# The state part's step list of a hybrid encoder layer, with its transposes and products at other places

### What is the reference?

```python
def ssd_chunked(x, dt, a, bmat, cmat, init):
    ...
    cb = jnp.einsum('bclgn,bcsgn->bcgls', cc, bc)
    y_diag = jnp.einsum('bcgls,bcgrls,bcsgrp->bclgrp', cb, ldec, xd)
    decay_st = jnp.exp(a_cs[..., -1:] - a_cs)
    st = jnp.einsum('bcsgn,bcgrs,bcsgrp->bcgrpn', bc, decay_st, xd)
    chunk_dec = jnp.exp(a_cs[..., -1])
    def step(carry, inp):
        s_c, d_c = inp
        return carry * d_c[..., None, None] + s_c, carry
    ...
    y_off = jnp.einsum('bclgn,bcgrpn,bcgrl->bclgrp', cc, prev, jnp.exp(a_cs))
    y = (y_diag + y_off)
    ...
def ssm_branch(...):
    ...
    y = y + d_skip * xs
    y = y * silu(z)                                    # the gated output
    yg = y.reshape(b, L, SSM_GROUPS, D_SSM // SSM_GROUPS)
    yg = yg * lax.rsqrt(jnp.mean(yg * yg, axis=-1, keepdims=True) + EPS)
```

### What was edited?

The list of one state window gets other places. `s1` of every tile but the fifth stands earlier, `s2` of every tile later, `s2q` later, `s3` four places and `s4` two places later. The order of the steps on VectorE stays. No step is added or taken out.

```diff
--- before.py
+++ after.py
@@ -187,13 +187,13 @@
     within = {
         0: some(conv_steps(g, 2, 0, (None, None, None, 1, 3, 6)) + conv_steps(g, 3, 0, (7, 10, 14, 18, 22, None))) + ((20, ("prep", g)),),
         1: some(conv_steps(g, 3, 0, (None,) * 5 + (6,))) + ((12, ("cst", g)), ),
-        2: ((6, ("s1", g, 0)), (16, ("s1b", g, 0))),
-        3: ((0, ("s1", g, 1)), (3, ("s2", g, 0)), (16, ("s1b", g, 1))),
-        4: ((0, ("s1", g, 2)), (2, ("s2q", g, 0)), (3, ("s2", g, 1)), (16, ("s1b", g, 2)), (23, ("s2q", g, 1))),
-        5: ((0, ("s1", g, 3)), (1, ("s2", g, 2)), (7, ("s1b", g, 3)), (9, ("s1", g, 4)), (9, ("s2q", g, 2)), (10, ("s2", g, 3)),
-            (16, ("s1b", g, 4)), (19, ("s2q", g, 3)), (20, ("s2", g, 4))),
-        6: ((7, ("s2q", g, 4)), (18, ("s3a", g))),
-        7: ((2, ("s3b", g)), (11, ("s3", g)), (20, ("s4", g))),
+        2: ((2, ("s1", g, 0)), (14, ("s1b", g, 0)), (20, ("s1", g, 1))),
+        3: ((8, ("s2", g, 0)), (12, ("s1b", g, 1)), (20, ("s1", g, 2))),
+        4: ((4, ("s2q", g, 0)), (8, ("s2", g, 1)), (12, ("s1b", g, 2)), (20, ("s1", g, 3))),
+        5: ((0, ("s2q", g, 1)), (3, ("s2", g, 2)), (6, ("s1b", g, 3)), (9, ("s1", g, 4)), (11, ("s2q", g, 2)), (12, ("s2", g, 3)),
+            (16, ("s1b", g, 4)), (20, ("s2q", g, 3)), (21, ("s2", g, 4))),
+        6: ((8, ("s2q", g, 4)), (18, ("s3a", g))),
+        7: ((2, ("s3b", g)), (15, ("s3", g)), (22, ("s4", g))),
         8: ((14, ("fetch",)),) * (g == 1),
     }
     if g == 0:
```

### Where does the old version spend its time?

How to read it: one execution, slowest core, us unless ns; L and a number is a source line. 1 busy time by engine, 2 the same in 40 slices (tenths; PEclk the granted TensorE clock), 3 DMA queues, 4 the chain that set the end, 5 groups by cost and what they waited for, 6 DMA issues and landing times. The chain is left out here.

```text
span 2070.6 us, 36938 instructions
## 1 busy us (share of the span) xinstructions
PE 1989.0 (96%) x14875; PEld 1936.4 (94%) x14875; DVE 947.5 (46%) x1621; ACT 746.4 (36%) x1352; POOL 419.8 (20%) x522
## 2 busy tenths in 40 slices
PE   5999999995999999999999999999999999999998
PEld 5999999994999998999899899999999999999997
DVE  4433442445575367436743673113454543343344
ACT  5221221233454455445554554333222322122123
POOL 1000000002644344424442543223111000000000
PEclk9999999997999999999999999999999999999999
DMA  5222222222223412431242125314434222222221
GB/s 145 69 84 79 81 81 82 71 77 92 67 85 119 138 51 67 137 120 54 78 157 87 54 85 160 99 49 150 130 108 119 82 82 81 82 81 82 82 66 61
DMA packets 224703, 190.02 MB, mean 92 GB/s; under 512 B 10128, under 2 KB 211936, under 8 KB 223424
## 3 DMA queue, kind: packets, MB, share of 16 engines
q1 hardware_dynamic: 219520, 173.53, 27.8%
q0 software_dynamic: 4512, 14.55, 2.3%
q10 hardware_dynamic: 544, 0.17, 0.0%
HBM read 168.89 MB, written 19.33 MB: 91 GB/s over the span
## 5 line engine op out<-in xcount | busy, mean ns | idle before, releaser
L1631 PE MATMUL ps<-xah,wh 128*128 128x296 f32 (+1 forms) x2352 | 520.5, 302 | 14.4 <-DVE xal L1244 10.2
L1631 PE MATMUL ps<-xah,wl 128*128 128x296 f32 (+1 forms) x2352 | 516.7, 301 | 0.0
L1631 PE MATMUL ps<-xal,wh 128*128 128x296 f32 (+1 forms) x2352 | 511.7, 299 | 0.0
L1631 PEld LDWEIGHTS ps<-xah,wh 128*128 128x128 f32 x2352 | 378.9, 189 | 17.6 <-issue 9.4
L1631 PEld LDWEIGHTS ps<-xal,wh 128*128 128x128 f32 x2352 | 381.1, 189 | 0.0
L1631 PEld LDWEIGHTS ps<-xah,wl 128*128 128x128 f32 x2352 | 379.3, 189 | 0.5
L771 POOL TENSOR_TENSOR wl<-raw,wh 128x512 fp32r<-128x512 f32 (+1 forms) x184 | 229.4, 1255 | 409.1 <-ACT wh L882 408.9
L1631 PE MATMUL ps<-xbh,wh 128*128 128x288 f32 (+1 forms) x1312 | 281.0, 295 | 1.0 <-DVE xbl L1244 1.0
L1631 PE MATMUL ps<-xbl,wh 128*128 128x288 f32 (+1 forms) x1312 | 281.3, 295 | 0.0
L1631 PE MATMUL ps<-xbh,wl 128*128 128x288 f32 (+1 forms) x1312 | 281.3, 295 | 0.0
L874 ACT ACTIVATE wh<-raw 128x2048 fp32r<-128x2048 f32 x84 | 160.1, 1906 | 243.3 <-PE ps L1631 243.3
(11 more groups left out here) (252 smaller groups left out, 2354.1 us busy)
## 6 DMA issues: line engine op xcount, KB each, us to landing
raw<-in_ffn_w_in_dram SPq DMA_DIRECT2D x88, 512.0 KB, 5.0
raw<-in_w_in_dram SPq DMA_DIRECT2D x80, 512.0 KB, 4.7
raw<-in_ffn_w_out_dram SPq DMA_DIRECT2D x32, 512.0 KB, 4.0
brow<-acs_rows SPq DMA_DIRECT2D x8, 1184.0 KB, 6.6
raw<-in_w_br_ssm_dram SPq DMA_DIRECT2D x16, 512.0 KB, 4.0
raw<-in_ffn_w_out_dram SPq DMA_DIRECT2D x16, 384.0 KB, 3.4
bias<-bias_rows SPq DMA_DIRECT2D x32, 160.0 KB, 4.7
os_spill<-yT SPq DMA_DIRECT2D x8, 592.0 KB, 3.0
```

Source lines behind the costliest of these rows:

```text
L1631: ins = pe.matmul(bank(b + a, half), w[:, slot, k, j * P:(j + 1) * P], x[:, k, a * half:(a + 1) * half], start=(k == 0 and w is wh and x i ...
```

### How long did it take before?

| | |
|---|---|
| time, median of 3 runs | 2073.06 us (2070.95 to 2073.16) |
| the profiled execution: its time, its span | 2072.41 us, 2070.6 us |
| TensorE busy, matmul | 1989.0 us, 96% |
| TensorE weight loads (overlap matmul) | 1936.4 us, 94% |
| VectorE busy | 947.5 us, 46% |
| ScalarE busy | 746.4 us, 36% |
| GpSimd busy | 419.8 us, 20% |
| mean granted TensorE clock | 0.989 |

### What was predicted before the run?

TensorE was taken as the limit, with only its idle waits to win or lose: -4.3 - 3.5 + 3.7 + 1.5 = -2.6, taken to -3.5 for less GpSimd contention, giving 2069.5 us, range 2063.5 to 2075.

### Did it help?

New time over old: 1.0030, so close to no change.

| | before | after |
|---|---|---|
| time, median (12 runs each) | 2072.43 us | 2078.73 us (2077.67 to 2080.09) |
| ratio after/before, 95% interval | | 1.0030 (1.0022 to 1.0038) |
| the profiled execution, span | 2070.6 us | 2076.4 us |
| VectorE busy | 947.5 us | 957.8 us |
| GpSimd busy | 419.8 us | 422.7 us |

What follows compares the result with a forecast made beforehand.

Steps and rivals of the forecast that it cites:

- the gated output: TensorE before the gated output's transposes: four places later gives 1.1 us more cover in each of four windows, 4.3 of 6.0 us.
- the xsk wait: TensorE before the product needing xsk: nine places further from the first tile's transposes, 1.1 us, covers it; 3.5 us goes.
- the first tile: First tile's transposes, four places forward, wait 0.5 us for ScalarE's convolution-state copy in eight windows: +3.7 us.
- VectorE's cbm and mb: Long units: VectorE's chain starts after the second product step, now put back; TensorE's waits grow +0.2 us a window, +1.5.
- VectorE might meet less of GpSimd's work: VectorE beside GpSimd: a little more gain if their work meets less, taking the sum from -2.6 to -3.5 us.
- The way it was said to end slower: VectorE's chain sets each window's end; later products push mb and cbm back 0.8 us, 6.4 in all: 2075; slower 0.14.

### Why was the prediction wrong?

The forecast was 2069.5 us, 3.5 us below the 2073.06 then known of the kernel before, with 2075 as the upper end; the kernel took 2078.73, 6.3 us above the kernel before (2072.43 over twelve runs). It added up waits of TensorE: -4.3 us for the gated output, -3.5 for the xsk wait, +3.7 for the first tile, +1.5 for VectorE's cbm and mb, and -0.9 because VectorE might meet less of GpSimd's work. On VectorE, eb are the differences ahead of a tile's decay, cbm its masked B·C product, and mb is made of both; on GpSimd, xd, xdd and xsk are the tile's three scaled copies of x. Each of the four passes has two state windows, the second with attention behind it.

- **The main cause.** VectorE and GpSimd slow each other, and the change brought their work together. The transposes of a tile release GpSimd's three products xd, xdd, xsk; VectorE comes to that tile's eb by its own order, behind its work on an earlier tile's products. With transposes forward and products back, GpSimd is at work while eb and mb are running: eb went from 421 to 508 ns a piece, mb from 791 to 947, together from 99 to 119 us, while other instructions of VectorE gave some of it back (yg went from 742 to 643 ns, y from 589 to 486). With the transposes alone forward the kernel took 2080.03 us, all of the loss and more. With one wait added that lets GpSimd start a tile's products only after that tile's eb, that kernel took 2071.61 us, and the changed kernel 2072.84 instead of 2078.73, the level of the kernel before: 5.9 us back.
- **What that does not explain.** The change also moved the gated output's transposes, and they alone gave 2067.61 us. Against that, the moves of transposes and products lost 11.1 us, and 5.2 of them stay with GpSimd held back. TensorE's waits for cbm stay too, 12.9 us in all; without that hold they were 10.6. No run changes what makes them by itself, so their cause is open.
- **The term that failed** is the last one, with the one before it. "VectorE meets less of GpSimd's work" was taken as a small gain of 0.9 us; VectorE met more of it, and its busy time rose by 10.3 us (957.8 against 947.5). And the +1.5 us taken for TensorE's waits for cbm and mb became +8.3 (from 7.6 to 15.9). Nothing in the sum let VectorE's instructions take longer than in the trace before, as if that did not depend on what GpSimd does at that moment.
- **Gated output, -4.3 us: right.** Its wait fell from 6.0 to 1.6 us, and with this part alone changed the kernel took 2067.61 us, 5.0 less.
- **xsk, -3.5 us: right as a wait, not as time.** The wait is gone, but waits for VectorE take its place: with the products alone moved back the xsk wait fell from 3.5 to 1.2 and mb from 4.0 to 0.6 us, while cbm rose from 3.6 to 11.6, and the time stayed at 2072.51 us.
- **First tile, +3.7 us: right as a wait (from 1.5 to 4.7, +3.2), not as time.** The kernel with the transposes forward and GpSimd held back has the same 4.7 us and is no slower than the kernel before.
- **The way it was said to end slower**, VectorE's chain pushed back by later products, 2075 us, named the right engine but not the part: products alone back cost nothing in all (2072.51 us). The size was short because VectorE itself became slower.
- **Where the parts meet.** Alone, the transposes cost 7.5 us, the products nothing, and the gated output gave 5.0: +2.5 in sum, against 6.3 together. In the first window of the first pass the parts add up: +1.50 for the transposes, -0.35 for the products, -1.19 for the gated output, together -0.04, and the changed kernel measured -0.04 (61.53 to 61.49 us). There the gain of the gated output was eaten by the slower VectorE (with the transposes alone forward and GpSimd held back the +1.50 becomes -0.18). In the second window, where the gated output had no wait to lose, transposes (+0.41) and products (+0.61) make 1.02, and together they cost 1.51, and 1.60 and 1.90 in the next two passes: this is where the changed kernel lost its time. There TensorE now stands 12 places behind a tile's products when it needs cbm, where it stood 21 before, and it waits for cbm at three of the five tiles (0.23, 0.23 and 0.77 us; in all eight windows 20 waits instead of 3). With GpSimd held back the longest of the three falls to 0.22 us, and 0.5 us of the 1.51 comes back; that the other two waits come of the shorter distance is argued, not shown. The first windows become 0.7 us shorter each by that hold.
- **The kernel before had a handicap.** In two of its four first windows the clock fell, at a cost of some 1.6 us (last section). In the state windows of the changed kernel, of the transposes alone and of the products alone it did not, so each of these looks about 1.6 us cheaper beside the kernel before than its moves are; that is an estimate from one profiled execution each.
- **Left open.** Which of GpSimd's instructions weigh most: its work on gates and weights moved too, and the added wait shifts all of it. And how much a different order on VectorE is worth by itself: with cbm and mb of a tile ahead of the earlier tile's work, the changed kernel took 2070.07 us (2064.0 and 2064.2 in the two of eleven executions whose clock stayed up) and lost all cbm waits, but VectorE's busy time also fell to 938.5 us, so the two can't be told apart in that run.

The Trainium skill, SBUF — State Buffer, section "Who interferes with whom", says that VectorE and GpSimd share a pair of ports: a VectorE instruction with two inputs in SBUF contends with a GpSimd one that reads SBUF, a tensor_scalar can do so too, and one with at most one SBUF input outside the two-port modes does not. The traces agree: mb (two inputs in SBUF) took 947 ns on the mean instead of 791 and eb (a tensor_scalar) 508 instead of 421, while spr, with one input from the matmul banks, took 272 ns in both.

### What carries over to other kernels?

When a step is moved in one engine's list, follow what its result releases on the other engines and lay that work over what runs there at the new time; a duration read from the old trace holds only for the old neighbours. VectorE and GpSimd are the pair to look at first: a group whose mean rises with shape and count unchanged is the mark of it (here eb from 421 to 508 ns), and one added wait that keeps the two apart tests it cheaply. Of a bundle of moves, run each alone: here one was worth 5.0 us, one nothing, and one cost 7.5. But do not count on the sum: it was +2.5, and together they cost 6.3.

### What did the runs show of the hardware that was not expected?

- The same four eb instructions on 128x128 took 0.87 us with GpSimd idle (the changed kernel with GpSimd held back) and 1.86 us beside GpSimd's three products on 128x256; on 80x80 they took 1.41 us before and 3.54 us beside five GpSimd instructions in a row. The spr instructions, with an input in the matmul banks, had the same mean in both kernels.
- TensorE's clock fell twice in the state windows of the kernel before, and not in those of the changed kernel. In the second pass, behind the wait for xsk, which in this kernel was 0.9 us at the longest, a stretch of 4 us had (the stretches of time, before and after: length, busy us of TensorE, weight loads, VectorE, ScalarE, GpSimd, then granted clock, DMA share, GB/s):

```profile
768.00:772.00 4.00, 4.00 (x23) 4.00 (x23) 3.79 (x11) 0.00 (x0) 3.92 (x6) 0.57 0.00 0
```

```profile
768.00:772.00 4.00, 3.94 (x26) 3.07 (x26) 2.33 (x10) 1.69 (x4) 3.92 (x6) 1.00 0.00 0
```

A mean of 0.57 is nearly the whole stretch at the lower of the two levels, 1.2 GHz. The first window of that pass took 62.33 us in the kernel before, against 61.53 in the first pass, so it cost 0.8 us there; the fourth pass was alike (0.57 from 1174 to 1178, window 62.38 us). The first and the third pass had the same wait for xsk (0.88 and 0.87 us) and no fall, so that wait alone does not decide it, and what does is not shown. Without these two the profiled execution of the kernel before would have been about 1.6 us shorter.
